# Attention parts in another order, the down bias ahead of the first job, and the split of the tokens moved from GpSimd to VectorE

**Trace summary.** One profiled execution on the slowest core, in us unless ns is written; L12 is line 12 of the kernel. 1 busy time (PEld: TensorE's weight loads), 2 busy tenths in 40 slices (PEclk: granted clock), 3 DMA queues, 4 the chain that ended last, 5 costly groups with the idle time before them and its releaser, 6 DMA issues.

```text
span 1171.7 us, 17652 instructions
## 1 busy us (share of the span) xinstructions
PE 963.7 (82%) x6958; PEld 394.1 (34%) x6959; DVE 285.9 (24%) x610; ACT 164.7 (14%) x307; POOL 51.9 (4%) x42
## 2 busy tenths in 40 slices
PE   4998998999998666666799977667777799879975
PEld 2665646343333212112243322222222233323321
DVE  1166645321122111112122111111111112213113
ACT  1104413210111001001011000000000001101102
POOL 1071312000000000000000000000000000000000
PEclk9999997999999878878999998879999899999998
DMA  9989593999999999999999999999999992999995
GB/s 348 351 309 369 203 353 146 394 415 391 418 418 417 418 417 418 418 418 418 418 418 418 418 418 418 418 418 419 417 418 418 417 416 100 420 418 419 418 414 217
DMA packets 83796, 447.99 MB, mean 382 GB/s; under 512 B 4312, under 2 KB 6428, under 8 KB 50908
## 3 DMA queue, kind: packets, MB, share of 16 engines
q1 hardware_dynamic: 82700, 445.77, 94.2%
q0 software_dynamic: 656, 1.86, 0.4%
q10 hardware_dynamic: 416, 0.00, 0.0%
HBM read 446.56 MB, written 1.06 MB: 382 GB/s over the span
## 4 chain that ended last, share of the span: by engine, by line
SPq 49%; PE 31%; DMA 11%; DVE 5%; issue 3%; ACT 1%; POOL 0%; DVEq 0%; ACTq 0%
SPq L317 44%; DMA mem<-in_w_gu_dram 9%; PE ps L856 8%; PE ps L880 4%; PE ps L834 4%; PE ps L653 2%; PE ps L876 2%; DMA mem<-in_w_ada_dram 2%; PE ps L489 2%; PE ps L802 1%; DVE mem L1144 1%; SPq L346 1%; PE ps L638 1%; DVE mem L1428 1%; PE ps L495 1%
## 5 line engine op out<-in xcount | busy, mean ns | idle before, releaser
L834 PE MATMUL ps<-mem 128*32 128x512 f32 x1472 | 211.5, 712 | 102.0 <-DMA mem<-in_w_gu_dram 101.9
L856 PE MATMUL ps<-mem 128*64 128x512 f32 x896 | 201.1, 602 | 23.5 <-DMA mem<-in_w_gu_dram 23.5
L834 PEld LDWEIGHTS ps<-mem 128*32 128x32 f32 x1472 | 45.5, 120 | 245.8 <-DMA mem<-in_w_gu_dram 157.2
L1414 DVE TENSOR_SCALAR mem<-ps 64x512 f32<-64x512 f32 x23 | 15.7, 683 | 435.0 <-PE ps L834 435.0
L856 PEld LDWEIGHTS ps<-mem 128*64 128x64 f32 x896 | 64.7, 138 | 152.7 <-issue 112.7
L876 PE MATMUL ps<-mem 128*32 128x512 f32 x736 | 87.4, 605 | 18.9 <-DVE mem L1428 9.8
L880 PE MATMUL ps<-mem 128*64 128x512 f32 x448 | 99.2, 595 | 4.3 <-DVE mem L1428 4.3
L1074 ACT ACTIVATE mem<-mem 128x512 f32<-128x512 f32 x37 | 23.3, 630 | 507.9 <-DVE mem L1414 310.9
L802 PE MATMUL ps<-mem 64*128 64x512 f32 x296 | 77.7, 645 | 0.7 <-ACT mem L1081 0.7
L1419 DVE TENSOR_SCALAR mem<-ps 128x512 f32<-128x512 f32 x14 | 9.7, 691 | 275.5 <-PE ps L856 275.5
L734 PE MATMUL ps<-mem 128*128 128x64 bf16 x1728 | 62.1, 193 | 0.0
(11 more groups left out here) (234 smaller groups left out, 669.0 us busy)
## 6 DMA issues: line engine op xcount, KB each, us to landing
mem<-in_w_gu_dram SPq DMA_DIRECT2D x128, 2048.0 KB, 25.8
mem<-in_w_down_dram SPq DMA_DIRECT2D x63, 2048.0 KB, 30.6
mem<-in_w_ada_dram SPq DMA_DIRECT2D x11, 2048.0 KB, 17.5
mem<-in_w_in_dram SPq DMA_DIRECT2D x3, 2048.0 KB, 19.3
mem<-in_w_o_dram SPq DMA_DIRECT2D x1, 4096.0 KB, 22.5
mem<-in_w_ada_dram SPq DMA_DIRECT2D x2, 1024.0 KB, 18.9
mem<-in_w_down_dram SPq DMA_DIRECT2D x2, 1024.0 KB, 27.6
mem<-in_w_in_dram SPq DMA_DIRECT2D x1, 1664.0 KB, 20.0
```

The source lines that it names most:

```text
L834: last = mm(ps[FEW * g:FEW * g + FEW, GATE, :], xgT[:, kk * SLOT:kk * SLOT + FEW], weights(m, u)[:, k, 512 * g:512 * g + 512], start=False ...
L856: last = mm(ps[SLOT * g:SLOT * g + SLOT, GATE + bank, :], xgT[:, kk * SLOT:(kk + 1) * SLOT], weights(m, u)[:, k, bank * F + 512 * g:bank * ...
```

**Old kernel.**

| what | value |
| --- | --- |
| time, median of 3 runs (lowest, highest) | 1172.28 us (1169.77, 1173.38) |
| the profiled execution's own time | 1173.54 us |
| its span in the profile | 1171.7 us |
| TensorE matmul (PE) busy | 963.7 us, 82% |
| VectorE (DVE), ScalarE (ACT), GpSimd (POOL) busy | 24%, 14%, 4% |
| HBM read, mean rate | 446.56 MB, 382 GB/s |

**Reference program.**

```python
D_MODEL, SEQ, N_EXPERTS, TOP_K, D_EXPERT = 1024, 256, 32, 4, 1024
mod = jax.nn.silu(c) @ w_ada[l] + b_ada[l]
sh1, sc1, gt1, sh2, sc2, gt2 = jnp.split(mod, 6, axis=-1)
h = _rmsnorm(x, g_pre_mix[l]) * (1 + sc1[:, None, :]) + sh1[:, None, :]
z = h @ w_in[l]
# q, k, v of both mixers from z: 8 heads each, softmax attention over 256 tokens, causal by chunks of 64
o = jnp.concatenate([o_a, o_b], axis=-1) @ w_o[l]
x = x + gt1[:, None, :] * _rmsnorm(o, g_post_mix[l])
h = _rmsnorm(x, g_pre_ffn[l]) * (1 + sc2[:, None, :]) + sh2[:, None, :]
# mixture of experts on h
logits = (xt @ w_router + b_router).astype(jnp.float32)
top_val, top_idx = lax.top_k(logits, TOP_K)
gates = jax.nn.softmax(top_val, axis=-1)
gu = xb @ w_gu[eb] + b_gu[eb]                       # per expert, on its tokens
gate = jnp.minimum(gu[:, :D_EXPERT], SWIGLU_LIMIT)
up = jnp.clip(gu[:, D_EXPERT:], -SWIGLU_LIMIT, SWIGLU_LIMIT)
y = ((up + 1) * gate * jax.nn.sigmoid(gate * SWIGLU_ALPHA)) @ w_down[eb] + b_down[eb]
# y times its gate is summed per token into f
x = x + gt2[:, None, :] * _rmsnorm(f, g_post_ffn[l])
```

**Patch.** The attention's parts run in the order mixer 0 block 1, mixer 0 block 0, mixer 1 block 0, mixer 1 block 1. The second norm's scale row is no longer spread over the partitions and multiplied into the tokens by GpSimd; the scale is applied per column after the gather (VectorE, one more instruction per job), and the split into bf16 parts is done by ScalarE and VectorE, the first block's in the projection stage. The router's shift term is reduced on VectorE and added up by one matmul. The count of the jobs is worked out ahead of the positions. The down bias goes from the first job to the time before it, around a gather in two pieces. The ninth unit is asked for when the residual is done.

```diff
-SPREAD = {GT1: 3, GT2: 5, SC2: 6}
+SPREAD = {GT1: 3, GT2: 5}
+PARTS = [(0, 1), (0, 0), (1, 0), (1, 1)]
+for mixer, b in PARTS:
+    n = 4 // (b + 1)
+    order = list(range(HEADS)) if mixer == 0 else [0, 2, 4, 6, 1, 3, 5, 7]
+    GROUPS += [(mixer, b, order[i:i + n]) for i in range(0, HEADS, n)]
...
 # sync engine: the ninth unit
-            sp.wait_ge(S["gath_ps"], 1)
-            sp.wait_ge(S["rest_ok"], TH)
+            sp.wait_ge(S["x1_ok"], 2 * TH)
             load(sp, 1, 1, 0)
...
 # GpSimd
-            row_out(SC2)
-            pool.wait_ge(L["rows"], 48)
-            row_spread(SC2)
...
-                nc.gpsimd.tensor_tensor(hs[:, t, :], xs[:, t, :], bc[SC2], ALU.mult).then_inc(S["hs_ok"], 1)
-            for t in range(TH):
-                pool.wait_ge(S["hb_ok"], TH + t + 1)
-                nc.gpsimd.tensor_tensor(rest[t], rest[t], hb[:, t, 1, :], ALU.subtract).then_inc(S["rest_low"], 1)
...
 # TensorE
-            for _ in range(4):
+            for _ in range(9):
                 mm(ps[0:32, 7, 0:1], zero.to_broadcast([P, 32]), zero, start=True, stop=True)
...
             pe.wait_ge(S["lat_T"], 1)
-            pe.wait_ge(S["sums_ok"], 1)
-            pe.wait_ge(S["ones_ok"], 1)
-            ada_end(GT1, 7, QW)
-
...
             last.then_inc(S["q_ps"], 1)
+            pe.wait_ge(S["sums_ok"], 1)
+            pe.wait_ge(S["ones_ok"], 1)
+            ada_end(GT1, 7, QW)
...
-            pe.wait_ge(S["wr_sc_ok"], 1)
-            for k in range(KC):
-                last = mm(ps[:, 2, 0:E], cols[:, KC + k:KC + k + 1].to_broadcast([P, P]), wr[:, k, :],
-                          start=(k == 0), stop=(k == KC - 1))
-            last.then_inc(S["sh_ps"], 1)
+            pe.wait_ge(S["wr_sc_ok"], 2)
+            mm(ps[:, 2, 0:E], ones.to_broadcast([P, P]), shr, start=True, stop=True).then_inc(S["sh_ps"], 1)
...
-            keep_clock(3, 3)
+            keep_clock(4, 3)
...
-            pe.wait_ge(S["hs_ok"], TH)
+            pe.wait_ge(S["GT_sb"], 1)
+            pe.wait_ge(L["bd"], 16)
+            bias_down((0, 2))
             pe.wait_ge(S["sel_ok"], 1)
-            gather_first(range(KC)).then_inc(S["gath_ps"], 1)
-            end_rows()
-            keep_clock(1, TR)
+            gather_first(range(3))
             pe.wait_ge(S["je_ok"], 1)
...
-            keep_clock(3, TR)
+            gather_first(range(3, KC)).then_inc(S["gath_ps"], 1)
+            bias_down((1, 3))
...
             def add_before(job):
-                with pe.If(job < 1):
-                    pe.wait_ge(S["GT_sb"], 1)
-                    pe.wait_ge(L["bd"], 16)
-                    for t in range(TH):
-                        bias_down(t)
-                with pe.Else():
+                with pe.If(job >= 1):
...
 # VectorE: end of add_norm(1), and ahead of the logits
+                if t == 1:
+                    lower_remainder(0)
...
+            link(v.tensor_tensor(wr_sh, wr, cols[:, KC:2 * KC].unsqueeze(2).to_broadcast([P, KC, E]), ALU.mult))
+            v.tensor_reduce(shr, wr_sh.rearrange("p k e -> p e k"), AX.X, ALU.add).then_inc(S["wr_sc_ok"], 1)
+            remainder(0)
             add_norm(1)
...
-            remainder(0)
+            v.tensor_copy(bsel, cst[0:3 * E, C_SEL3:C_SEL3 + 1].to_broadcast([3 * E, SLOT]))
             dve.wait_ge(S["lg_ps"], 1)
...
             def shift_rows(job):
...
-                v.tensor_tensor(xgT.rearrange("p (k s) -> p k s", k=KC), ps[:, 4, :].rearrange("p (k s) -> p k s", k=KC),
-                                cols[:, KC:2 * KC].unsqueeze(2).to_broadcast([P, KC, SLOT]), ALU.add).then_inc(
-                                    S["xg_ok"], 1)
+                v.tensor_tensor(rows, ps[:, 4, :].rearrange("p (k s) -> p k s", k=KC),
+                                cols[:, 0:KC].unsqueeze(2).to_broadcast([P, KC, SLOT]), ALU.mult).then_inc(
+                                    S["xg_scaled"], 1)
+                dve.wait_ge(S["xg_scaled"], job + 1)
+                v.tensor_tensor(rows, rows, cols[:, KC:2 * KC].unsqueeze(2).to_broadcast([P, KC, SLOT]),
+                                ALU.add).then_inc(S["xg_ok"], 1)
```

More of the change, by code:

```diff
@@ L167, in build @@
         bc1 = take([P, D], start=KC * SEQ)
-        bc2 = take([P, D], start=KC * SEQ + D)
         bd = mod[0:E, 0:4, :].rearrange("p v n -> p (v n)")
@@ L171, in build @@
         wr_sc = gain[:, 2, :].rearrange("p (k e) -> p k e", k=KC)
+        wr_sh = gain[:, 3, :].rearrange("p (k e) -> p k e", k=KC)
+        shr = gain[:, 1, 0:E]
         GT = gain[0:E, 1, :]
@@ L176, in build @@
         hb = take([P, TH, 3, D], BF16)
-        hs = take([P, TH, D], start=0)
         bc_gt2 = take([P, D])
-        bc = {GT1: bc1, SC2: bc2, GT2: bc_gt2}
+        bc = {GT1: bc1, GT2: bc_gt2}
         xgT = take([P, KC * SLOT])
@@ L200, in build @@
         x1T = [take([P, KC, P], start=base_hb + 2 * D), take([P, KC, P], start=base_actT)]
-        rest = [take([P, D], start=base_gm), take([P, D], start=base_actT)]
+        rest = take([P, D], start=base_gm)
         out_sb = take([P, TH, D], start=base_hb)
@@ L252, in build @@
             "x", "c", "cst", "bada", "gain", "gcol", "wq", "wkv", "relb", "bgu", "adaA", "adaB", "winA", "winQ", "winK",
-            "winV", "gt1", "wo", "sh2", "sc2", "gt2", "rows", f"bc{GT1}", "brt", f"bc{SC2}", f"bc{GT2}", "wr", "bd", "dn_end")}
+            "winV", "gt1", "wo", "sh2", "sc2", "gt2", "rows", f"bc{GT1}", "brt", f"bc{GT2}", "wr", "bd", "dn_end")}
         for n in ("adaA", "adaB", "gt1", "sh2", "sc2", "gt2"):
@@ L262, in build @@
             "wo_ps", "o_rms", "o_sq", "o_add", "x1_ok", "x1_sq", "x1_add", "x1_rms", "x1T_ps", "x1T_sb", "col2_ps",
-            "wr_sc_ok", "sh_ps", "scale_ok", "hs_ok", "hb_ok", "rest_ok", "rest_low", "rows_clear",
+            "wr_sc_ok", "sh_ps", "scale_ok", "xg_scaled", "hb_ok", "rest_ok", "rest_low", "rows_clear",
             "lg_ps", "g_exp", "gate_ok", "M_ok", "G_ok", "cnt_ps", "nb_ok", "end_ps", "je_ok", "row_ps", "tab_ok", "pos_ok", "GT_ps",
@@ L466, in _ @@
             pool.dma_start(brt, b_router.partition_broadcast(P)[:, 0, :]).then_inc(L["brt"], 16)
-            row_out(SC2)
-            pool.wait_ge(L["rows"], 48)
-            row_spread(SC2)
             pool.wait_ge(S["col2_ps"], 1)
             pool.dma_start(bd, b_down[0]).then_inc(L["bd"], 16)
-            pool.wait_ge(L[f"bc{SC2}"], 16)
-            pool.wait_ge(S["wo_ps"], 2 * TH)
-            for t in range(TH):
-                pool.wait_ge(S["x1_ok"], 2 * t + 2)
-                nc.gpsimd.tensor_tensor(hs[:, t, :], xs[:, t, :], bc[SC2], ALU.mult).then_inc(S["hs_ok"], 1)
-            for t in range(TH):
-                pool.wait_ge(S["hb_ok"], TH + t + 1)
-                nc.gpsimd.tensor_tensor(rest[t], rest[t], hb[:, t, 1, :], ALU.subtract).then_inc(S["rest_low"], 1)
         @block.tensor
@@ L589, in _ @@
             last.then_inc(S["q_ps"], 1)
+            pe.wait_ge(S["sums_ok"], 1)
+            pe.wait_ge(S["ones_ok"], 1)
+            ada_end(GT1, 7, QW)
             pe.wait_ge(S["vc_sb"], 1)
-            pe.wait_ge(S["mod_ok"], 3)
             pe.wait_ge(L["wkv"], 16)
@@ L595, in _ @@
                 for n in range(2):
+                    if (t, n) == (1, 1):
+                        pe.wait_ge(S["mod_ok"], 3)
                     last = mm(ps[:, 4 + 2 * t + n, :], ckvT[:, t * P:(t + 1) * P],
@@ L665, in _ @@
                     ada(v, 7, col, rows)
-                part = 2 * mixer + b
+                part = PARTS.index((mixer, b))
                 if part >= 2 and i and GROUPS[i - 1][:2] != (mixer, b):
@@ L751, in _ @@
             trie = cst[0:E, C_TRIE:C_TRIE + E + 1]
[L752 to L760, removed]
             pe.wait_ge(S["G_ok"], 1)
@@ L765, in _ @@
             last.then_inc(S["GT_ps"], 1)
+            pe.wait_ge(S["nb_ok"], 1)
+            mm(ps[0:JOBS, 3, 0:E], nb.to_broadcast([E, JOBS]), trie[:, 1:E + 1], start=True, stop=True)
+            mm(ps[0:JOBS, 3, E:2 * E], nb.to_broadcast([E, JOBS]), ident[0:E, 0:E], start=True, stop=True)
+            mm(ps[0:JOBS, 3, 2 * E:3 * E], nb.to_broadcast([E, JOBS]), trie[:, 1:E + 1], start=True, stop=False)
+            mm(ps[0:JOBS, 3, 2 * E:3 * E], few_neg.to_broadcast([E, JOBS]), ident[0:E, 0:E], start=False,
+               stop=True).then_inc(S["end_ps"], 1)
             def gather_first(chunks):
@@ L770, in gather_first, with bias_down @@
                     for t in range(TH):
-                        last = mm(ps[:, GATE, k * SLOT:(k + 1) * SLOT], hs[:, t, k * P:(k + 1) * P], selG[:, t, 0, :],
+                        last = mm(ps[:, GATE, k * SLOT:(k + 1) * SLOT], xs[:, t, k * P:(k + 1) * P], selG[:, t, 0, :],
                                   start=(t == 0), stop=(t == TH - 1))
                 return last
-            pe.wait_ge(S["hs_ok"], TH)
+            def bias_down(banks):
+                for b in banks:
+                    t, n = divmod(b, 2)
```

(47 more changed lines are left out.)

**Effect.** Run time went down by 0.52%.

The changed kernel takes 1166.89 us (median of 20 runs, 1161.03 to 1176.76), the kernel before, timed together with it, 1171.82 us (20 runs, 1169.77 to 1180.22). The ratio is 0.9948, with a 95% interval of 0.9928 to 0.9967: 4.9 us faster, by the medians. The profiled execution gained more: its span is 1161.0 us in place of 1171.7, its own time 1163.99 in place of 1173.54. It was the second shortest of the 20. Five of the 20 executions of the kernel before took 1178.8 to 1180.2 us and the others at most 1175.8; of the changed kernel's one took 1176.8 and the others at most 1172.9. Why the profiled execution and the median differ is a part of what follows.

A forecast was written before the change was run, and what follows sets the result against it. The weight stream binds, so time follows the first gate and up products' start: 1.3 + 2.0 + 0.9 + 0.5 + 2.5 = 7.2 us earlier, plus 0.8 in the first job, 8 together: 1164 us, 1159 to 1169 in 8 cases of 10.

The forecast's parts named there:

- The time follows the start of the first gate and up products: Expert loop: a later unit's transfer waits for the first expert's products, so time follows their start, at 207.4 us before.
- 1.3 us by the remainder and 0.9 us by earlier transposes: Ahead of the logits: first block's remainder leaves, 1.28 us; one shift matmul lets second block's transposes start about 0.9 earlier.
- 2.0 us by GpSimd out of VectorE's way at the gates: Gate scaling: without GpSimd's subtraction beside them, two tiny VectorE instructions take some 0.3 us instead of 2.33, saving 2.0.
- 0.5 us by two heads in the first attention group: Attention's start: two heads in the first group shorten the pipeline's fill by some 0.5 us.
- 2.5 us between the gates and the start of the first products: Gather and down bias replacing filler: at most 1 us gained at half clock, about 5 if it holds; 2.5 taken.
- a clock that holds: TensorE from the gates to the first products: clock may hold as the engine idles less, gaining about 5 us.
- 0.8 us of the 3.63 us of down bias that leave the first job: First job: loses 3.63 us of TensorE work; the stream was nearly full there, so only 0.8 us counts.
- 8 us in all, 1164 us: Whole kernel: start 7.2 us earlier plus 0.8 in the first job, 8 together, giving 1164 us; chance of faster 0.80.
- the ninth unit's earlier load frees the stream's restart: Weight stream: ninth unit, loaded in the idle stretch, makes its transfer free of the first products' start; no size given.

**Why the time fell, and where the prediction was right and wrong.**

The main cause: the chain from the residual to the gate rows (every token's gates laid out by expert) became shorter, because VectorE's first remainder (what rounding the first block's tokens to bf16 leaves) no longer stands ahead of the logits, and GpSimd's subtraction no longer runs beside the gates. In the traces this chain went from 12.4 us (before) to 7.8 us in two executions of the changed kernel and in two of its variants, which differ by 0.01 us, and to 7.9 in a third variant. Moving that one remainder behind the gates in the kernel before, by which GpSimd's subtraction comes later too, took 3.9 us off (ratio 0.9960, 0.9936 to 0.9984); the whole change, in a comparison of its own, took 4.9. That kernel's trace also had the full clock in the gather, so the gain of the move is shown, and not how much of it came by way of the clock. With GpSimd's subtraction alone put back beside the gates of the changed kernel, the chain was 9.1 us and the median 1166.63 us, where the changed kernel took 1168.26 on that chip: for GpSimd's part alone no gain in the total was shown.

- *The time follows the start of the first gate and up products.* Right. Two executions of the changed kernel started at 197.5 and 211.7 us and ended 963.5 and 962.9 us later; the kernel before ended 964.3 us after its start at 207.4. Over all eight traces, those of kernels with one part put back among them, the start ran from 194.1 to 211.7 us and the rest from 961.2 to 967.6.
- *1.3 us by the remainder and 0.9 us by earlier transposes, 2.2 together up to the logits.* Right in kind, a little small: from the residual's last addition to the logits 6.36 us became 3.66, so 2.7. The change also puts a VectorE subtraction of 1.2 us into this stretch, which the prediction left out; with it put back on GpSimd the stretch took 3.31 us, so it costs some 0.35.
- *2.0 us by GpSimd out of VectorE's way at the gates.* Right: from the logits to the gate rows 6.05 us became 4.11. With GpSimd's subtraction put back there, 5.82, and a VectorE conversion of 16 elements a partition took 1.88 us in place of 0.17. The Trainium skill, page GPSIMD Engine Reference, section 8, Key points, says that GpSimd shares its SBUF interfaces with VectorE and contends with VectorE instructions that read two SBUF inputs or run in a two-port mode. The trace agrees that one waits for the other (2.33 us for two instructions of four elements beside a GpSimd instruction of 2.12); which mode they ran in, no row shows.
- *0.5 us by two heads in the first attention group.* Not borne out. The first transposes did come 0.5 us earlier (113.35 against 113.85 us), and those of the second group too (116.04 against 116.54), but the projection began 0.8 later (145.79 against 144.99), and with the old order put back at 146.97. What the clock did in the attention hides the order: in three traces of the new order it held 1.00 and the projection began at 143.97 to 144.32 us, in two it fell to half for a while and the projection began at 145.79 and 153.49. The three traces of the old order all had such a stretch, so what the order is worth stays open.
- *2.5 us between the gates and the start of the first products, 1 at most at half clock and 5 at full.* This step failed: the middle is no execution. From the end of the gate rows to that start the kernel before took 16.1 us, with its gather at half clock. The changed kernel took 10.3 us in the execution with the full clock, 5.8 less, and 16.8 in the one at half clock, 0.7 more; three variants at half clock took 15.1, 15.1 and 17.1. The kernel before with only the remainder moved, its bias and filler matmuls as they were, took 11.8 at full clock, so most of the 5.8 us goes with the clock. The reason given for a clock that holds, that TensorE idles less, was not borne out: the same kernel had the full clock in the gather in one execution and half in another. The Trainium skill, page TensorE: Matmul & The Clock Gate, Part 1, says that how many matmuls run at the low clock varies from run to run of one kernel; these two executions agree (3.86 us of gather at 1.00, 6.58 at 0.50 for the most part).
- *0.8 us of the 3.63 us of down bias that leave the first job.* 0.8 by the two profiles (964.3 to 963.5 us from start to end), but that the number fits is luck: the kernel before with only the remainder moved, and so with an unaltered loop, had 961.2, so two executions differ by more than the term. In the changed kernel's second job TensorE waits 2.06 us where it waited 0.07 before. With the bias put back into the first job and nothing in its place, the start came at 194.1 us and the median was 1162.53 us, where the changed kernel took 1168.26 on the same chip: so moving the bias may have cost time. But four of the changed kernel's twelve executions there took over 1176 us, and the median of the other eight is 1165.5; the intervals against the kernel before (0.9827 to 0.9910 and 0.9892 to 0.9963) overlap, and it isn't settled.
- *8 us in all, 1164 us.* Direction and range right, the size too large: 4.9 us, 1166.89 us. The profiled execution, 10.7 us shorter than the one of the kernel before, had the full clock in the gather and was the second shortest of its 20 executions, so it does not stand for the median. The terms that may have been counted too high are the attention's 0.5 us and the 2.5 us behind the gates; how often the gather has which clock, one trace a kernel cannot say, so the share of each in the missing 3 us stays open. On the other side, the residual's first addition, held up by GpSimd's multiplication before (0.97 us, now 0.69), was left out of the sum. That the ninth unit's earlier load frees the stream's restart was given no number of its own; with that load put back behind the gather the kernel was 2.1 us under the kernel before in place of 4.9, with intervals that overlap, so it may be worth up to 3 us.

**What to carry to other kernels.**

Where one stage ends on a chain of tiny instructions, look in the trace for any that takes many times its usual length, and for what another engine does in just that time: a long GpSimd instruction beside them cost 2 us of the chain here, and moving one VectorE instruction took it away. Compare several executions of one kernel before a difference of a few us is read from one profile. A start that moves by several us with the clock should be forecast as two cases, not by the value between them.

**What the runs showed of the hardware.**

The same kernel had two quite different clocks in the attention: after a stretch in which TensorE was busy for 3.5 of 6 us and the granted clock was 0.83 to 0.84, one execution was back at 1.00 from 124 us on, the other stayed at 0.50 from 118 to 136 us although TensorE was busy in all of it. That cost 7.7 us at the start of the projection (153.49 against 145.79 us), more than the whole change gained.

A VectorE instruction of 16 elements a partition was held for nearly all of the GpSimd instruction beside it (1.88 us, GpSimd's 2.11), though it reads only one tensor. An addition of two tensors (128x512 f32) beside a GpSimd instruction of 2.34 us took 2.10 us in one trace and 0.97 in another, by where in that instruction it began, and ended 0.55 us behind it in both; with GpSimd idle it took 0.69.
